# Laying out modulation blocks, gate blocks and cached values as one long run per partition

**Trace summary.** The page is one execution under the profiler, slowest core; times in us unless marked ns, Lnnn a source line. Parts: engine busy times, 40 slices in busy tenths (PEclk is TensorE's granted clock), DMA queues, the critical chain, the costliest instruction groups (busy, mean ns, idle before and its releaser), DMA issues.

```text
span 1126.9 us, 22539 instructions; the slowest of 8 cores (1102.7 to 1126.9 us)
## 1 busy us (share of the span) xinstructions
PE 953.2 (85%) x8048; PEld 493.7 (44%) x8048; DVE 530.1 (47%) x922; ACT 577.2 (51%) x887; POOL 83.1 (7%) x125
## 2 busy tenths in 40 slices
PE   0499999888999869674688996899799999999997
PEld 0344454544555434332245543445444545445453
DVE  2543443233454875432355644566521535253447
ACT  2166765551626375773367775678635543517130
POOL 2010000000111111002001020000000000000001
PEclk9999999998999999995899998899989999999999
DMA  9988992897995584269969979463275031230203
GB/s 265 326 274 186 201 200 71 218 272 239 239 225 136 124 220 90 98 126 220 236 180 183 191 147 226 146 221 113 76 219 99 22 129 75 76 139 11 95 19 131
DMA packets 94875, 182.14 MB, mean 162 GB/s; under 512 B 19560, under 2 KB 58616, under 8 KB 93360
## 3 DMA queue, kind: packets, MB, share of 16 engines
q1 hardware_dynamic: 50416, 126.05, 37.3%
q0 software_dynamic: 44352, 54.66, 24.5%
HBM read 152.04 MB, written 52.46 MB: 181 GB/s over the span
## 4 chain that ended last, share of the span: by engine, by line
PE 63%; DMA 15%; DVE 7%; ACT 7%; issue 5%; SPq 3%; DVEq 0%; ACTq 0%; POOLq 0%
PE psd L1065 11%; PE psd L1055 10%; PE psd L1236 7%; PE psb L1170 7%; PE psd L1206 6%; PE psd L1122 4%; PE psd L1195 4%; DMA XY<-xs 3%; PE psd L1141 3%; PE psb L991 2%; DMA WAR<-sW 2%; DMA KV<-ebias 2%; DMA FB<-w_ada 2%; DVE BNS L1621 2%; DMA YR<-sY 1%
## 5 line engine op out<-in xcount | busy, mean ns | idle before, releaser
L1409 ACT ACTIVATE PT<-psd 128x768 bf16<-128x768 f32 (+1 forms) x236 | 178.3, 774 | 101.5 <-PE psd L1122 99.4
L1055 PE MATMUL psd<-HT,W0B 128*128 128x512 bf16 (+2 forms) x672 | 151.1, 372 | 1.8 <-DVE KV L1603 1.2
L1055 PEld LDWEIGHTS psd<-HT,W0B 128*128 128x128 bf16 x672 | 62.8, 101 | 66.3 <-issue 9.6
L1236 PE MATMUL psd<-WO,ZGA 128*128 128x512 bf16 x384 | 84.8, 379 | 0.0
L1591 DVE SCALAR_TENSOR_TENSOR QKT<-psd,PRM,TMP 128x512 bf16<-128x512 f32 (+2 forms) x56 | 39.9, 713 | 83.4 <-ACT TMP L1357 83.4
L1170 PE MATMUL psb<-W0B,ZGA 128*128 128x512 bf16 x200 | 64.7, 413 | 16.5 <-DVE XY L1716 8.2
L1065 PE MATMUL psd<-WAR,HT 128*128 128x512 bf16 x352 | 77.1, 379 | 1.8 <-DVE REG L1552 1.3
L1122 PE MATMUL psd<-W0B,KW 64*128 64x128 bf16 x792 | 52.8, 228 | 26.2 <-DMA W0B<-sQ 21.0
L1065 PE MATMUL psd<-W0B,HT 128*128 128x512 bf16 x280 | 65.9, 387 | 2.8 <-DVE KV L1603 2.8
L1716 DVE TENSOR_TENSOR XY<-psb,G 128x512 f32<-128x512 f32 x50 | 34.5, 690 | 70.8 <-PE psb L1170 70.5
L1346 ACT ACTIVATE SQ<-psd 128x512 bf16<-128x512 f32 (+2 forms) x56 | 31.3, 560 | 70.5 <-PE psd L1055 68.3
(11 more groups left out here) (175 smaller groups left out, 1631.1 us busy)
## 6 DMA issues: line engine op xcount, KB each, us to landing
WAR<-sW SPq DMA_DIRECT2D x34, 480.0 KB, 7.8
sY<-XY SPq DMA_DIRECT2D x25, 512.0 KB, 3.1
REG<-xs SPq DMA_DIRECT2D x19, 512.0 KB, 7.7
XY<-xs SPq DMA_DIRECT2D x17, 512.0 KB, 5.8
YR<-sY SPq DMA_DIRECT2D x16, 512.0 KB, 6.7
KV<-ebias SPq DMA_DIRECT2D x8, 832.0 KB, 7.2
REG<-w_ada POOLq DMA_DIRECT2D x12, 512.0 KB, 8.7
ys<-YR POOLq DMA_DIRECT2D x12, 512.0 KB, 2.9
```

The costliest lines, as they stand in the source:

```text
L1055: mm = pe.matmul(ps[:, :N], lhsT=w[:, k, col:col + 128], rhs=hT[:, k, :N], start=(k == 0), stop=(k == 7))
L1236: mm = pe.matmul(ps[:, :], lhsT=Z1[s % 2][:, k, jj * 128:(jj + 1) * 128], rhs=WO1[:, k, n * 512:(n + 1) * 512], start=(k == 0), stop=(k == 7))
L1409: act.activation(out=pt[:, :, 3 * gi:3 * gi + k, :].rearrange("p h a b -> p h (a b)"), in_=bank_s.tile(*lab)[:, :, :k * 128], func=AF.Exp) ...
```

**Old kernel.**

| what | value |
|---|---|
| median of 3 runs | 1127.9 us (1122.66 to 1128.74) |
| profiled execution, its own time | 1128.88 us |
| its span, slowest core (6) | 1126.9 us (cores from 1102.7) |
| PE, DVE, ACT busy | 85%, 47%, 51% |
| chain that ended last | PE 63%, DMA 15%, DVE 7%, ACT 7%, issue 5% |
| PE's waits for query loads, 505 to 700 us | 21.0 us in 3 waits, the longest 8.6 |
| granted clock of PE, 495-510, 510-525, 525-550, 550-575 us | 0.84, 0.50, 0.71, 1.00 |
| issue to landing, median of all | layer-1 blocks 8.7 us, layer-0 gate blocks 8.5, cached values 21.9, residuals XY<-xs 5.8 |

**Computes.**

```python
def ada_modulate(x, cond, norm_g, w_ada, b_ada):
    m = jax.nn.silu(cond) @ w_ada + b_ada
    shift, scale, gate = jnp.split(m, 3, axis=-1)
    h = rms_norm(x, norm_g) * (1.0 + scale[:, None, :]) + shift[:, None, :]
    return h, gate[:, None, :]
...
    # layer 0, sample tokens
    s_ctx = jnp.einsum('bjqhd,bmhd->bhjqm', q_r, k_ctx).astype(jnp.float32) * ATT_SCALE
    s = jnp.concatenate([s_win.reshape(bsz, H, ncb, NA_QCB, n_win), s_ctx], axis=-1)
    p = jax.nn.softmax(s, axis=-1).astype(v.dtype)
    return (jnp.einsum('bhjqkw,bkjwhd->bjqhd', p_win, vw)
            + jnp.einsum('bhjqm,bmhd->bjqhd', p_ctx, v_ctx))
...
    # both layers, both token groups
    y_sample = y_sample + gate * out
```

**Change tried.** The host now stores the 8 gate blocks of layer 0 and the 12 blocks of layer 1 so that each partition's part of a block is one run (4 KB and 8 KB of float32 in place of 8 runs of 512 B and 1 KB). Cached values come with their column of ones, as one run of 8320 B per partition in one transfer, in place of four transfers with runs of 256 B; the memset of the ones and its semaphore go. `w_ada_0` keeps only its first 2048 columns.

```diff
-    cvv = din("cvv", [512, 512])
+    cvv = din("cvv", [128, 4 * 520])
...
-    w_ada = [din("w_ada_0", [1024, 3072]), din("w_ada_1", [1024, 3072])]
+    w_ada_0 = din("w_ada_0", [1024, 2048])
+    w_gate_0 = din("w_gate_0", [8, 128, 1024])
+    w_mod_1 = din("w_mod_1", [12, 128, 2048])
...
         def mod_load(m):
-            pool.dma_start(out=WAQ[m % 2][:], in_=wav[0][:, :, 2048 + m * 128:2176 + m * 128]).then_inc(*waq_in[m % 2].landed(m))
+            pool.dma_start(out=WAQ[m % 2][:], in_=w_gate_0[m].rearrange("p (k n) -> p k n", k=8)).then_inc(*waq_in[m % 2].landed(m))
...
         pool.dma_start(out=CK, in_=ckT.rearrange("(c p) k -> p c k", p=128)).then_inc(*ck_in.landed("CK"))
-        pool.wait_ge(*cvo_done.of("CV"))
-        for j in range(4):
-            pool.dma_start(out=CV[:, j, :, 0:64], in_=cvv[j * 128:(j + 1) * 128, :].rearrange("p (h d) -> p h d", h=8)
-                           ).then_inc(*cv_in.landed(j))
+        pool.wait_ge(*phase_a_dve.of("end"))
+        pool.dma_start(out=CV[:].rearrange("p j h d -> p (j h d)"), in_=cvv).then_inc(*cv_in.landed("CV"))
 
         def mod1_load(m):
-            what, j = MODS1[m]
-            col = (2048 if what == "g" else 0) + j * 256
-            pool.dma_start(out=WAR1[m % 3], in_=wav[1][:, :, col:col + 256]).then_inc(*war_in[m % 3].landed(m))
+            pool.dma_start(out=WAR1[m % 3], in_=w_mod_1[m].rearrange("p (k n) -> p k n", k=8)).then_inc(*war_in[m % 3].landed(m))
...
-        pool.wait_ge(*phase_a_dve.of("end"))
         for m in range(3):
             mod1_load(m)
...
-                        pe.wait_ge(*cv_in.of(3))
+                        pe.wait_ge(*cv_in.of("CV"))
...
-        dve.memset(CV[:, :, :, 64:65], 1.0).then_inc(*cvo_done.up("CV"))
...
+def values_with_ones(v):
+    out = np.ones((4, 128, 8, 65), np.float32)
+    out[:, :, :, 0:64] = v.reshape(4, 128, 8, 64)
+    return np.ascontiguousarray(out.transpose(1, 0, 2, 3)).reshape(128, 4 * 520)
...
+def column_blocks(w, n):
+
+    return np.ascontiguousarray(w.reshape(8, 128, w.shape[1] // n, n).transpose(2, 1, 0, 3)).reshape(w.shape[1] // n, 128, 8 * n)
```

More of the change, by code:

```diff
@@ L582, in build_program @@
     w0v = w_in_0.rearrange("(k p) n -> p k n", p=128)
-    wav = [w.rearrange("(k p) n -> p k n", p=128) for w in w_ada]
-    ck_in, cv_in, cvo_done, wo0_in, fl_in = (sem(n) for n in ("ck_in", "cv_in", "cvo_done", "wo0_in", "fl_in"))
+    wav = w_ada_0.rearrange("(k p) n -> p k n", p=128)
+    ck_in, cv_in, wo0_in, fl_in = (sem(n) for n in ("ck_in", "cv_in", "wo0_in", "fl_in"))
     eb_in = sem("eb_in")
@@ L673, in sp_program @@
         for c in range(4):
-            sp.dma_start(out=FA[:, 2 * c:2 * c + 2, :], in_=wav[0][:, 2 * c:2 * c + 2, 1024:2048]).then_inc(*fa_in[c].landed("scale", c))
+            sp.dma_start(out=FA[:, 2 * c:2 * c + 2, :], in_=wav[:, 2 * c:2 * c + 2, 1024:2048]).then_inc(*fa_in[c].landed("scale", c))
         for c in range(4):
-            sp.dma_start(out=FB[:, 2 * c:2 * c + 2, :], in_=wav[0][:, 2 * c:2 * c + 2, 0:1024]).then_inc(*fb_in[c].landed("shift", c))
+            sp.dma_start(out=FB[:, 2 * c:2 * c + 2, :], in_=wav[:, 2 * c:2 * c + 2, 0:1024]).then_inc(*fb_in[c].landed("shift", c))
         for c in range(4):
@@ L1867 @@
     fm = lambda v, nb: f(v).reshape(nb, 128).T
-    shared = dict(w_ada_0=f(w_ada_0), w_ada_1=f(w_ada_1), w_in_0=f(w_in_0), w_out_0=f(w_out_0), w_in_1=f(f(w_in_1)[:, 1024:]), w_uT=f(f(w_in_1)[:, :1024].T),
+    shared = dict(w_ada_0=f(f(w_ada_0)[:, :2048]), w_gate_0=column_blocks(f(w_ada_0)[:, 2048:], 128),
+                  w_mod_1=column_blocks(f(w_ada_1), 256), w_in_0=f(w_in_0), w_out_0=f(w_out_0), w_in_1=f(f(w_in_1)[:, 1024:]), w_uT=f(f(w_in_1)[:, :1024].T),
                   pool_w=f(pool_w_1), w_out_1=f(w_out_1), ident=np.eye(128, dtype=np.float32),
@@ L1905 @@
                  ckT=np.ascontiguousarray(cache_k_0[b].reshape(512, 512).T),
-                 cvv=np.ascontiguousarray(cache_v_0[b].reshape(512, 512)),
+                 cvv=values_with_ones(cache_v_0[b]),
                  convw=taps.reshape(128, 513), smallp=sm, ebias=eb, band=bnd)
```

**Forecast.** The prediction took PE to wait for query loads in the ramp into attention and to carry the chain afterwards. Its one term, 8 us there, gave 1128 - 8 = 1120 us, range 1111 to 1129.

**Effect.** The kernel now needs 1.0% more time.

The kernel after takes 1139.8 us (median of 8 runs), the kernel before in the same comparison 1130.18 us. The ratio is 1.0102 with an interval of 1.0077 to 1.0127: slower by about 11 us, where 8 us faster was forecast. The medians are of all runs, while the ratio leaves out those in which one half of the chip ran at a lower clock, so it is not their quotient. The profiled execution after took 1138.15 us, its span is 1136.2 us on core 2.

A forecast was written before the change was run, and what follows sets the result against it.

The forecast's parts named there:

- nothing more there: Outside the ramp into attention: later MB matmuls did not wait, layer 0's gate blocks were hidden, the removed memset took under 0.1 us.
- The second step: Ramp into attention: fewer packets free 15 us of all sixteen engines, so residual and query loads land sooner, 8 us in all.
- 236 were forecast: Ramp into attention: 7168 short packets cost 466 engine-us, 512 long runs 230; the difference was to be freed.
- the 8.42 us wait for a query load: PE's wait at 546.42 in the ramp, ending a residual load and query load in series; most of it was to go.
- the 7 forecast: Residual load in the ramp into attention, 11.88 us before, was to land in about 7 us.
- the term forecast at -8 us: Ramp into attention: most of the 8.42 us query wait and 1 to 2 of the 3.93 us go, 8 us in all.
- The prediction's way to a slower time: Ramp: long runs hold engines while short query and key runs queue; a wait grows 6 us or more, 1134 us; slower 0.10.
- the 3.93 us wait: PE's wait for a query load at 525.85 in the ramp into attention; 1 to 2 us of it were to go.
- layer 0's gate blocks would do nothing: Layer 0's gate block loads were taken as hidden, so their longer runs were to gain nothing.

**Why the prediction was wrong.**

The main cause of the slower time is the narrower `w_ada_0`, which the prediction did not price at all. It listed what the change does to the cached values, the modulation blocks, the gate blocks and the memset, and ended "nothing more there". The failed step is that list: the diff also cuts `w_ada_0` from 3072 to 2048 columns, and the first loads of the kernel read 4 KB of each of its rows. With rows 8 KB apart a core's DMA moved 260 GB/s in place of 320 from 10 to 40 us, the shift blocks landed in 31.1 us in place of 23.2, and the first convolution matmul came at 244.8 us in place of 233.7. Given to the kernel before alone, this layout made it 0.91% slower (0.50 to 1.33%); taken from the kernel after by keeping the 3072 columns, 1.02% became 0.25% (-0.03 to 0.52%). The bytes and the runs of these loads were the same in both; the cost was in where the rows lie.

The Trainium skill, "DMA: Bandwidth & Descriptors", section "Latency and other measured facts", tells of copies between tensors in device memory that slow down when the row pitch is a large power of two (164 GB/s at 2 MiB against 207 at 512 KiB), names aliasing of memory channels as an inference, and advises to pad the pitch or to lay blocks out contiguously. The loss and both cures showed here at a pitch of 8 KB already: 512 B of padding brought the rate to 307 to 314 GB/s, and two tensors without gaps to 319 to 327. As those two tensors have a power-of-two pitch of 4 KB, the measurement here points to the addresses left out, every other 4 KB, more than to the power of two. That half of the memory's paths then stand idle is an inference that fits all four layouts; no run shows it directly.

The second step was that fewer packets in the ramp into attention would let the residual and query loads land sooner, 8 us in all. Here two things missed. The first is the price. The prediction took a packet's cost as hardly dependent on its size, 65 ns for each of the 7168 short runs of cached values and modulation blocks, and 0.45 us for each of the 512 long ones, for which it named no source. In the packet records of the slowest cores a run of 256 B took 32 ns on average, one of 1 KB 68 ns, and the long ones of 8 KB 0.38 us (modulation) and 0.43 us (cached values). So all these loads took 339 us of engine time, summed over the sixteen DMA engines, before and 202 after: 137 us were freed, where 236 were forecast.

The second is who gains. On the slowest core the software queue's packets from 505 to 545 us fell from 7449 to 2127, the modulation blocks landed in 22.6 us in place of 33.9, and the 8.42 us wait for a query load went. The residual load, issued 15 us later than before, landed in 8.0 us, near the 7 forecast. But the short loads of Sync's queue landed later: the median query load of that stretch took 22.4 us in place of 10.8, and the median load of gates, which the prediction had not looked at, 23.1 in place of 10.8. PE stood still for 14.74 us behind the first gates, where it had waited 1.53 before. The ramp, from the first attention matmul to the first modulation matmul, became 64.3 us in place of 60.5. So the term forecast at -8 us measured +3.8 us. In the four kernels with the long runs in the ramp, whatever their row pitch, it is 63.3 to 64.9 us; in the three with the old short ones 60.5 to 61.1; and with the long runs issued later 59.6. The loads with long runs are what lengthened it, and their later issue moved the wait to a query load that then took 16.86 us on one core. Their length is one reason that fits. Another is that GpSimd issues them within 2.2 us in place of 6.1, so that their bytes stand in the queue sooner; no run separates the two. In the time of the whole kernel the long runs' cost is not told from nothing: with rows 12 KB apart and the long runs in place it is the 0.25% above.

The prediction's way to a slower time named this mechanism, long runs ahead of short ones, and priced it at 1134 us by a growth of the 3.93 us wait. Short loads were held back as it said, but at another wait: that one shrank to 2.59 us, and the wait behind the gates took its place. As the ramp lost 3.8 us and not 6, this way alone would not have brought the time measured. The Trainium skill, same page, section "Queues, rings and completion order", says that an engine takes turns between the queues it has work for, a packet at a time. The trace agrees in direction: with packets of 0.38 to 0.43 us on the software queue in place of 32 to 68 ns, Sync's queue moved 3.20 MB from 505 to 545 us in place of 4.21 on the slowest core, and one issue of a key load was held for 10.15 us.

That layer 0's gate blocks would do nothing was not shown wrong: alone they measured 0.37% faster with an interval that reaches 0.02% slower. In the profiles the stretch from convolution to attention is 272.8 us with them alone in place of 277.1, which may be part of why 11.1 us at the convolution were 4.2 at attention. It is not shown: with shift and scale as two tensors without gaps, a kernel that has these gate blocks too, the stretch took 276.4 us.

PE's granted clock was lower for longer too. Before, it stood at the lower of its two levels (0.50, 1.2 GHz of 2.4) from 510 to 525 us and at a mean of 0.71 from 525 to 550, in which PE was busy for 13.49 us; after, with PE busy for 7.67 us of the same stretch, it stood at 0.50 until 550. What of the 3.8 us is the clock's, no run shows. These are the rows of the slowest core, first before, then after (stretch, length, busy time of PE, PE's weight loads, DVE, ACT and POOL, clock, DMA share, GB/s):

```profile
510.00:525.00 15.00, 5.00 (x60) 3.04 (x60) 2.44 (x6) 4.56 (x8) 7.87 (x9) 0.50 1.04 230
525.00:550.00 25.00, 13.49 (x110) 5.68 (x110) 6.59 (x18) 5.97 (x10) 0.00 (x0) 0.71 1.27 203
```

```profile
510.00:525.00 15.00, 5.90 (x62) 3.23 (x62) 4.70 (x8) 8.20 (x15) 3.84 (x6) 0.50 1.05 237
525.00:550.00 25.00, 7.67 (x59) 3.07 (x57) 2.39 (x8) 3.20 (x6) 0.00 (x0) 0.50 0.93 191
```

**What to carry to other kernels.**

When a tensor is cut or split for one load, look at every other load that reads it: a new row pitch changes their addresses even when their bytes and runs stay. Check the first loads of a kernel first, as little work stands ahead to hide them. And before making the runs of a background transfer longer, find every short transfer that shares the engines with it, not only the one that ends the chain today; fewer packets free engine time (137 us here), but each one holds an engine longer (0.38 us in place of 68 ns for a modulation block's). A short wait in the trace before, as the 1.53 us behind the gates, can be the one that grows.

**What the runs showed of the hardware.**

With first loads that take 4 KB from each row, a core's DMA moved 314 to 326 GB/s from 10 to 40 us with rows 12 KB apart, 307 to 314 with 8704 B, 260 to 275 with 8 KB, and 319 to 327 with 4 KB, that is without gaps, all eight cores loading at once. Padding by 512 B was nearly as good as closing the gaps in the rate, yet the convolution still began 5 us later than before.

On GpSimd's queue, which converts float32 to bfloat16 on the way, a packet took 32 ns on average for a run of 256 B, 68 ns for 1 KB and 0.38 us for 8 KB (slowest core of the kernel before and after). So eight runs of 1 KB took 1.4 times the engine time of one run of 8 KB.
